# A hybrid retention and state-space layer: the first stage's weights, tiles and modulation in another order

## Chip, cores and metric

One Trainium2 chip, 8 cores. Each core runs the same program on one sample of the batch of 8, with no exchange between cores. The metric is the device time of the slowest core, in microseconds (us).

## What is computed

The layer is long; the change touches only its beginning. Cut to that, with `Dm` = 1024, 2048 latent tokens and 256 context tokens in each sample:

```python
mod_l = silu(c) @ w_mod + b_mod        # (8, 3072), own condition of each sample
mod_c = silu(c_ctx) @ w_mod + b_mod    # (3072,), the same for all
shift, scale, gate = split(mod, 3)
h = rmsnorm(tokens, norm_pre) * (1 + scale) + shift   # mod_l for latent, mod_c for context tokens
proj = h @ w_in                        # (tokens, 14400): retention, SSD, gates
# retention and SSD scans in both directions, merge of the branches, w_out
x_new = x + gate_l * rmsnorm(out, norm_post)
```

`w_mod` is 1024 x 3072 in float32 (12.6 MB), the tokens of a sample are 2304 x 1024 in float32 (9.4 MB).

## The kernel before, in words

The program has five stages, `stage_h`, `stage_r` (retention), `stage_p`, `stage_s` (SSD) and `stage_o` (output), each written out engine by engine as `on_sp`, `on_pe`, `on_act`, `on_dve`, `on_pool`. What stands in one engine's function runs there in the written order; between engines there are semaphores only (`ct.step` or `ct.dma` counts up, `ct.at` is waited for). After each stage `join` (L125) makes every engine wait until all engines but SP have drained.

`stage_h` (L151) makes `hT`, the normed, modulated tokens with the model dimension on the partitions: 8 chunks (`kc`) x 2304 tokens in bfloat16. It has two parts.

The modulation comes first. SP fetches small constants (L170 to L173; `rowsb`, L172, is the post norm's weight and the gate's bias, broadcast to 128 partitions, 1 MB) and then `w_mod` in twelve blocks of 256 columns (L177) into two buffers `wst`, a block only when TensorE has used the one two before. `scc` is silu of the sample's condition and of the context's, as 128 x 8 x 2. For each block TensorE makes the weights stationary, 128 x 128 at a time, and multiplies them with the two columns of `scc` (L195): the result stands in `ps_mod` as 24 columns of 128 values for each condition. The last four blocks (the gate) are also multiplied the other way, with `sccrep` (the condition repeated 128 times) stationary (L199), so that the gate stands as a row on all partitions. One float32 matmul is two records in the trace. VectorE then adds the bias (L233) and makes `sc1` = (1 + scale) * norm weight (L237), `shf` (L240) and the gate row `Gt` (L235, L242).

The tiles come second, 18 of 128 tokens (two of the context, sixteen latent), in three buffers `xt`, on the same SP queue behind all of `w_mod` (L182). ScalarE squares and sums a tile (L221) and takes the root (L223); VectorE takes the reciprocal (L247) and writes the normed tile as bfloat16 into `xb` (L251, two buffers); TensorE transposes its 8 chunks into one PSUM bank (L207, two banks in turn); VectorE reads them out in 8 operations that apply scale and shift (L254) into `hT`. VectorE takes the tiles one after another: `xb` of a tile, then the 8 operations of the same tile. When `xb` of tile 8 is there, the POOL queue fetches the first head's weights for `stage_r`, `wR`, in four transfers that convert from float32 to bfloat16 (L262). At its end SP stores `Gt` (L184) and fetches the rotation tables `ropet` (L186).

`stage_r` begins on TensorE with `k_context` (L354), which needs `wR` and `hT`; its constants `dlt`, `io` and `ko` are issued on SP after the join.

## Time and profile before

| what | us |
|---|---|
| median of 3 runs | 2521.85 |
| lowest, highest run | 2499.3, 2529.11 |
| profiled execution | 2415.92 |
| its span, slowest core | 2414.8 |
| spans of the eight cores | 2400.9 to 2414.8 |
| granted TensorE clock, mean | 0.90 of full |

The profiled execution is another execution than the three runs, and 4% shorter than their median; its rows are read as durations and as an order of events. Around its span lies 1.1 us. Of the span TensorE's matmuls are busy for 81%, VectorE 58%, ScalarE 44%, GpSimd 26%. PE means TensorE, PEld its weight loads, DVE VectorE, ACT ScalarE, POOL GpSimd, SP the queue of SyncE. The granted clock is a share of 2.4 GHz: 1.00 is 2.4, 0.50 is 1.2 GHz.

### The profile page before, as it was taken

To read this page: it belongs to the slowest core of one execution; us is meant where nothing else is said; L and a number is where in the kernel's file an instruction comes from. 1 tells how busy PE (TensorE), PEld (TensorE's weight loads), DVE (VectorE), ACT (ScalarE), POOL (GpSimd) and SP (SyncE) were. 2 spreads that over 40 slices of the span, in tenths; PEclk is the share of its full clock that TensorE was granted. 3 is DMA by queue.
4 is the path that set the end of the run, shared out by engine and by line. 5 is a ranking of instruction groups with operands and counts; after the bars stand their busy time and mean duration, and the time that the engine had idled before them with its cause. 6 is when DMAs were issued, how large, how long until landed. Compare 5 with 4: busy or idle time off the path is not lost.

```text
span 2414.8 us, 37514 instructions; the slowest of 8 cores (2400.9 to 2414.8 us)
## 1 busy us (share of the span) xinstructions
PE 1947.4 (81%) x11496; PEld 982.4 (41%) x11496; DVE 1396.4 (58%) x1891; ACT 1069.7 (44%) x1886; POOL 617.7 (26%) x616
## 2 busy tenths in 40 slices
PE   7827998989988557968788787869687738999996
PEld 7713444444433423434344343434344313444442
DVE  0163555445555357989889797979888821111125
ACT  0122535435353244655656564656556532323223
POOL 0001233333333213232322323232322200002225
PEclk9858999999999778979899897979899669999999
DMA  4472204113010222111111111111110055463142
GB/s 145 130 165 54 32 18 57 23 29 51 23 27 23 40 49 22 18 24 23 18 24 24 23 23 22 20 24 23 24 18 14 12 128 145 105 162 106 38 166 113
DMA packets 161920, 131.84 MB, mean 55 GB/s; under 512 B 40210, under 2 KB 152850, under 8 KB 161299
## 3 DMA queue, kind: packets, MB, share of 16 engines
q1 hardware_dynamic: 93090, 97.86, 12.9%
q0 software_dynamic: 68640, 31.59, 11.5%
q8 instruction: 101, 1.65, 0.3%
q14 instruction: 89, 0.73, 0.1%
HBM read 134.27 MB, written 26.74 MB: 67 GB/s over the span
## 4 chain that ended last, share of the span: by engine, by line
PE 58%; DVE 13%; issue 11%; ACT 8%; DMA 4%; POOL 3%; SPq 1%; DVEq 1%; ACTq 0%; POOLq 0%
PE ps_all L1087 9%; PE ps_all L1646 8%; PE ps_all L379 6%; PE ps_all L368 4%; PE ps_all L1638 4%; PE ps_all L1111 3%; PE ps_all L195 3%; PE ps_all L1109 3%; DVE s_acc L1381 2%; PE ps_all L1096 2%; DMA s_wst<-w_ret_o 2%; DVE s_Ms L1391 1%; DVE s_Tb L1435 1%; PE ps_all L401 1%; PE ps_all L1657 1%
## 5 line engine op out<-in xcount | busy, mean ns | idle before, releaser
L1381 DVE SCALAR_TENSOR_TENSOR s_acc<-s_raw,s_vecs,s_acc 128x2308 f32<-128x2308 f32 (+1 forms) x128 | 331.8, 2592 | 5.7 <-DVE s_acc L1378 0.5
L1087 PE MATMUL ps_all<-s_hT,s_wxS 128*128 128x512 bf16 (+1 forms) x1216 | 288.5, 391 | 35.7 <-POOLq L129 17.0
L1522 POOL TENSOR_TENSOR s_xwf<-s_XB,s_wall 128x256 bf16<-128x256 bf16 x136 | 156.2, 1149 | 451.9 <-PE ps_all L1192 451.7
L379 PE MATMUL ps_all<-s_wR,s_hT 128*128 128x512 bf16 x1088 | 255.5, 386 | 12.1 <-ACT s_Gs L543 11.8
L1646 PE MATMUL ps_all<-s_yB,s_wo 128*128 128x512 bf16 x1024 | 234.2, 382 | 22.9 <-ACT s_wo L1671 22.9
L1087 PEld LDWEIGHTS ps_all<-s_hT,s_wxS 128*128 128x128 bf16 x1216 | 122.5, 105 | 165.8 <-issue 64.6
L1257 ACT ACTIVATE s_Dec<-ps_all 128x512 f32<-128x512 f32 x256 | 147.2, 596 | 79.6 <-PE ps_all L1111 75.0
L1522 POOL TENSOR_TENSOR s_xwb<-s_XB,s_wall 128x256 bf16<-128x256 bf16 x136 | 104.8, 782 | 228.9 <-ACT s_XB L1312 148.5
L379 PEld LDWEIGHTS ps_all<-s_wR,s_hT 128*128 128x128 bf16 x1088 | 105.7, 99 | 136.0 <-issue 27.4
L1646 PEld LDWEIGHTS ps_all<-s_yB,s_wo 128*128 128x128 bf16 x1024 | 100.9, 99 | 146.7 <-issue 27.8
L1391 DVE TENSOR_TENSOR s_Ms<-ps_all,s_Dec 128x1024 bf16<-128x1024 f32 x128 | 155.6, 1216 | 0.4 <-issue 0.4
L1270 ACT ACTIVATE s_raw<-ps_all 128x512 f32<-128x512 f32 (+1 forms) x152 | 85.2, 561 | 126.4 <-PE ps_all L1087 126.1
L1638 PE MATMUL ps_all<-s_hT,s_wg 128*128 128x512 bf16 x512 | 124.3, 387 | 20.3 <-DMA s_wg<-w_in 11.6
L589 ACT ACTIVATE s_yn<-ps_all,s_nmr,s_rstd 128x512 f32<-128x512 f32 x64 | 46.3, 774 | 196.3 <-DVE s_nmr L711 196.3
L1708 DVE TENSOR_TENSOR s_mT<-ps_all,s_sg 128x512 bf16<-128x512 f32 x32 | 22.0, 691 | 191.4 <-PE ps_all L1646 160.7
L1096 PE MATMUL ps_all<-s_hT,s_wzS 128*128 128x512 bf16 x512 | 124.6, 391 | 3.1 <-issue 1.3
L368 PE MATMUL ps_all<-s_hT,s_wR 128*128 128x512 bf16 x512 | 121.6, 387 | 5.6 <-ACT s_KT L534 5.6
L1684 ACT ACTIVATE s_sg<-ps_all 128x512 f32<-128x512 f32 x64 | 37.6, 592 | 192.5 <-PE ps_all L1638 192.5
L677 DVE COPY s_yT<-ps_all 128x512 bf16<-128x512 bf16 x64 | 27.2, 424 | 150.4 <-PE ps_all L467 150.4
L1400 DVE TENSOR_TENSOR s_gi<-ps_all,s_ecs 128x512 bf16<-128x512 f32 x128 | 87.5, 684 | 38.5 <-PE ps_all L1134 38.0
L1712 DVE TENSOR_TENSOR s_tm<-ps_all,s_sg 128x512 f32<-128x512 f32 x32 | 22.0, 691 | 144.9 <-PE ps_all L1646 138.4
L1109 PE MATMUL ps_all<-s_negm,s_identb 128*128 128x512 bf16 x256 | 104.4, 408 | 0.9 <-ACT s_Dec L1257 0.8
(210 smaller groups left out, 3867.3 us busy)
## 6 DMA issues: line engine op xcount, KB each, us to landing
s_wst<-w_mod SPq DMA_DIRECT2D x12, 1024.0 KB, 5.2
s_xt<-x SPq DMA_DIRECT2D x16, 512.0 KB, 4.4
s_wR<-w_in POOLq DMA_DIRECT2D x8, 1024.0 KB, 12.3
yrT_scr<-s_yT SPq DMA_DIRECT2D x32, 256.0 KB, 2.4
s_wxS<-w_in POOLq DMA_DIRECT2D x32, 256.0 KB, 4.5
ysT_scr<-s_ysT SPq DMA_DIRECT2D x64, 128.0 KB, 1.9
s_yB<-yrT_scr SPq DMA_DIRECT2D x4, 2048.0 KB, 16.6
s_wst<-w_ret_o SPq DMA_DIRECT2D x32, 256.0 KB, 2.8
```

The source lines that it names most:

```text
L368: ins = pe.matmul(ps, lhsT=wR["kq".index(kind)][:, kc, t * 128:(t + 1) * 128], rhs=hT[:, kc, 256 + b * 512:768 + b * 512], start=(kc == 0) ...
L379: ins = pe.matmul(ps, lhsT=hT[:, kc, tt * 128:(tt + 1) * 128], rhs=wR[2 if kind == "v" else 3][:, kc, :], start=(kc == 0), stop=(kc == 7))
L1087: ins = pe.matmul(ps[:, 0:w], lhsT=wx[k % 2][:, kc, :], rhs=hT[:, kc, t0:t0 + w], start=(kc == 0), stop=(kc == 7))
L1096: ins = pe.matmul(ps, lhsT=wz[:, kc, fc * 128:(fc + 1) * 128], rhs=hT[:, kc, 256 + blk * 512:768 + blk * 512], start=(kc == 0), stop=(kc = ...
L1109: pe.matmul(bank(d), lhsT=identb[:], rhs=negm[:, d, :], start=True, stop=False)
L1257: act.activation(out=Dec[c % 2][:, d, :], in_=bank(d), func=AF.Exp).then_inc(*ct.step("Dec", g, c, d))
L1381: dve.scalar_tensor_tensor(out=acc[:, u:2308], in0=raw[k % 2][:, u + kk:2308 + kk], scalar=wk, in1=acc[:, u:2308], op0=ALU.mult, op1=ALU.a ...
L1391: dve.tensor_tensor(out=Ms[c % 2][:].rearrange("p d r i -> p (d r) i"), in0=bank(4)[:, 0:128].unsqueeze(1).broadcast_to([128, 8, 128]), in ...
L1400: dve.tensor_tensor(out=gi[c % 2][:].rearrange("p d (r q) -> p d r q", q=64), in0=bank(5).rearrange("p (d r q) -> p d r q", d=2, r=4), in1 ...
L1522: return pool.tensor_tensor(out=out[:].rearrange("p (r q) -> p r q", q=64), in0=XB[g % 2][:, t, 0:256].rearrange("p (r q) -> p r q", q=64) ...
L1638: ins = pe.matmul(bank(2 + u % 2), lhsT=wg[n % 2][:, kc, f * 128:(f + 1) * 128], rhs=hT[:, kc, 256 + tb * 512:256 + (tb + 1) * 512], start ...
L1646: ins = pe.matmul(bank(u % 2), lhsT=wo[n % 2][:, kc, f * 128:(f + 1) * 128], rhs=yB[:, tb, kc, :], start=(kc == 0), stop=(kc == 15))
```

## The change

In `stage_h` the modulation and the tiles are interleaved. One list, `order`, gives the order for SP and TensorE: block `w` 0, tile 0, block 1, tiles 1 and 2, block 2, tile 3, and so on, with three tiles to two blocks. `wst` gets four buffers, `xt` five. The matmul of a block is turned round: `scc`, two columns, is stationary, the block's 256 columns stream, and the result is two rows (`ps_row`, six banks). ScalarE copies the first 2048 columns of the rows out in four pieces (`rowm`), after tiles 4, 7, 10 and 13; behind block 9, TensorE turns them into columns with sixteen small matmuls against a 2 x 2 identity (`ps_col`). VectorE copies each transposed tile into `hT` as it is (`untouched`), one tile behind `xb`, and scale and shift are applied to `hT` in place (`modulate`): to the two context tiles and to twelve latent ones after tile 15, to the last four at the end. The gate is a row on one partition. `sccrep` and the broadcast `rowsb` are gone; `cct` is fetched first; `ropet` is issued ahead of the store of `Gt`. `on_pool` is unchanged. Other stages are unchanged.

```diff
-            wst = [sb("wst0_%d" % i, [128, 8, 256], F32, ph) for i in range(2)]
-            rowsb = sb("rowsb", [128, 2048], F32, ph)
-            Gt = sb("Gt0", [128, 1024], F32, ph)
+            wst = [sb("wst0_%d" % i, [128, 8, 256], F32, ph) for i in range(4)]
+            grow = sb("grow", [1, 2048], F32, ph)
+            Gt = sb("Gt0", [1, 1024], F32, ph)
...
-            sccrep = sb("sccrep", [128, 8, 128], F32, ph)
-            modv = sb("modv", [128, 24, 2], F32, ph)
-            xt = [sb("xt%d" % i, [128, 1024], F32, ph) for i in range(3)]
+            ident2 = sb("ident2", [2, 2], F32, ph)
+            rowm = sb("rowm", [2, 2048], F32, ph)
+            modv = sb("modv", [128, 16, 2], F32, ph)
...
-            ps_mod = bank(0)[:, 0:48]
-            ps_gate = bank(1, 2)
-            pst = [bank(3).bitcast(BF16), bank(4).bitcast(BF16)]
+
+            ps_row = ps_all[0:2, 0:3072]
+            ps_col = bank(0)[:, 0:32]
+            pst = [bank(6).bitcast(BF16), bank(7).bitcast(BF16)]
+
+            order = []
+            for u in range(12):
+                order.append(("w", u))
+                order += [("x", t) for t in range(u * 3 // 2, (u + 1) * 3 // 2)]
 
             def on_sp():
+                sp.dma_start(out=cct[:].rearrange("p a b -> p (a b)"), in_=cct_d[:, :]).then_inc(*ct.dma("cct", 0))
...
-                sp.dma_start(out=rowsb[:], in_=rows_d[0:1, 0:2048].partition_broadcast(128)).then_inc(*ct.dma("consts", 3))
-                sp.dma_start(out=cct[:].rearrange("p a b -> p (a b)"), in_=cct_d[:, :]).then_inc(*ct.dma("consts", 4))
-                for u in range(12):
-                    if u >= 2:
-                        sp.wait_ge(*ct.at("modmm", u - 2))
-                    sp.dma_start(out=wst[u % 2][:], in_=w_mod_v[:, :, u * 256:(u + 1) * 256]).then_inc(*ct.slot("wmod", u % 2, u))
-                for t in range(18):
-                    src = ctx_d[t * 128:(t + 1) * 128, :] if t < 2 else x_d[(t - 2) * 128:(t - 1) * 128, :]
-                    if t >= 3:
-                        sp.wait_ge(*ct.at("xb", t - 3))
-                    sp.dma_start(out=xt[t % 3][:], in_=src).then_inc(*ct.slot("xin", t % 3, t))
+                sp.dma_start(out=grow[:], in_=rows_d[0:1, 0:2048]).then_inc(*ct.dma("consts", 3))
+                sp.dma_start(out=ident2[:], in_=identf_d[0:2, 0:2]).then_inc(*ct.dma("consts", 4))
+                for kind, n in order:
+                    if kind == "w":
+                        if n >= 4:
+                            sp.wait_ge(*ct.at("modmm", n - 4))
+                        sp.dma_start(out=wst[n % 4][:], in_=w_mod_v[:, :, n * 256:(n + 1) * 256]).then_inc(*ct.slot("wmod", n % 4, n))
+                    else:
+                        src = ctx_d[n * 128:(n + 1) * 128, :] if n < 2 else x_d[(n - 2) * 128:(n - 1) * 128, :]
+                        if n >= 5:
+                            sp.wait_ge(*ct.at("xb", n - 5))
+                        sp.dma_start(out=xt[n % 5][:], in_=src).then_inc(*ct.slot("xin", n % 5, n))
+                for j in range(2):
+                    sp.dma_start(out=ropet[:, j, :], in_=ropet_d[:, j * NLAT:(j + 1) * NLAT]).then_inc(*ct.dma("ropet", j))
...
             def on_pe():
-                pe.wait_ge(*ct.at("sccrep", 0))
-                for u in range(12):
-                    pe.wait_ge(*ct.landed("wmod", u))
-                    for j in range(2):
-                        col = (u * 2 + j) * 2
+                pe.wait_ge(*ct.at("scc", 0))
+                pe.wait_ge(*ct.at("consts", 4))
+                for kind, n in order:
+                    if kind == "w":
+                        pe.wait_ge(*ct.landed("wmod", n))
                         for kc in range(8):
-                            ins = pe.matmul(ps_mod[:, col:col + 2], lhsT=wst[u % 2][:, kc, j * 128:(j + 1) * 128], rhs=scc[:, kc, :],
-                                            start=(kc == 0), stop=(kc == 7))
-                    if u >= 8:
+                            ins = pe.matmul(ps_row[:, n * 256:(n + 1) * 256], lhsT=scc[:, kc, :], rhs=wst[n % 4][:, kc, :], start=(kc == 0), stop=(kc == 7))
+                        ins.then_inc(*ct.step("modmm", n))
+                        if n == 9:
+                            pe.wait_ge(*ct.at("rowm", 3))
+                            for f in range(16):
+                                ins = pe.matmul(ps_col[:, 2 * f:2 * f + 2], lhsT=rowm[:, f * 128:(f + 1) * 128], rhs=ident2[:], start=True, stop=True)
+                            ins.then_inc(*ct.step("modcol", 0))
+                    else:
+                        pe.wait_ge(*ct.at("xb", n))
+                        if n >= 2:
+                            pe.wait_ge(*ct.at("hraw", n - 2))
                         for kc in range(8):
-                            ins = pe.matmul(ps_gate[:, (u - 8) * 256:(u - 7) * 256], lhsT=sccrep[:, kc, :], rhs=wst[u % 2][:, kc, :],
-                                            start=(kc == 0), stop=(kc == 7))
-                    ins.then_inc(*ct.step("modmm", u))
-                for t in range(18):
-                    pe.wait_ge(*ct.at("xb", t))
-                    if t >= 2:
-                        pe.wait_ge(*ct.at("hT", t - 2))
-                    for kc in range(8):
-                        ins = pe.transpose(pst[t % 2][:, kc * 128:(kc + 1) * 128], xb[t % 2][:, kc * 128:(kc + 1) * 128], identb[:])
-                    ins.then_inc(*ct.step("xtr", t))
+                            ins = pe.transpose(pst[n % 2][:, kc * 128:(kc + 1) * 128], xb[n % 2][:, kc * 128:(kc + 1) * 128], identb[:])
+                        ins.then_inc(*ct.step("xtr", n))
             def on_act():
...
+                    if t in (4, 7, 10, 13):
+                        q = (t - 4) // 3
+                        act.wait_ge(*ct.at("modmm", 2 * q + 1))
+                        act.activation(out=rowm[:, q * 512:(q + 1) * 512], in_=ps_row[:, q * 512:(q + 1) * 512], func=AF.Copy).then_inc(*ct.step("rowm", q))
             def on_dve():
+                def untouched(t):
+
+                    dve.wait_ge(*ct.at("xtr", t))
+                    dve.tensor_copy(out=hT[:, :, t * 128:(t + 1) * 128], in_=pst[t % 2].rearrange("p (k t) -> p k t", k=8)).then_inc(*ct.step("hraw", t))
+
+                def modulate(t0, t1):
+
+                    which = 1 if t0 < 2 else 0
+                    dve.wait_ge(*ct.at("hraw", t1 - 1))
+                    for kc in range(8):
+                        h = hT[:, kc, t0 * 128:t1 * 128]
+                        ins = dve.tensor_scalar(out=h, in0=h, scalar1=sc1[:, kc, which:which + 1], scalar2=shf[:, kc, which:which + 1], op0=ALU.mult, op1=ALU.add)
+                    ins.then_inc(*ct.step("hT", t0))
+
                 dve.wait_ge(*ct.at("nlg", 1))
...
                 for t in range(18):
...
-                    dve.tensor_scalar(out=xb[t % 2][:], in0=xt[t % 3][:], scalar1=rs[:, t:t + 1], scalar2=None, op0=ALU.mult).then_inc(*ct.step("xb", t))
-                    dve.wait_ge(*ct.at("xtr", t))
-                    for kc in range(8):
-                        ins = dve.tensor_scalar(out=hT[:, kc, t * 128:(t + 1) * 128], in0=pst[t % 2][:, kc * 128:(kc + 1) * 128],
-                                                scalar1=sc1[:, kc, which:which + 1], scalar2=shf[:, kc, which:which + 1], op0=ALU.mult, op1=ALU.add)
-                    ins.then_inc(*ct.step("hT", t))
+                    dve.tensor_scalar(out=xb[t % 2][:], in0=xt[t % 5][:], scalar1=rs[:, t:t + 1], scalar2=None, op0=ALU.mult).then_inc(*ct.step("xb", t))
+                    if t > 0:
+                        untouched(t - 1)
+                    if t == 16:
+                        dve.wait_ge(*ct.at("modcol", 0))
+                        dve.tensor_tensor(out=modv[:], in0=ps_col.rearrange("p (a b) -> p a b", b=2),
+                                          in1=vecs[:, V_BMOD:V_BMOD + 16].unsqueeze(2).broadcast_to([128, 16, 2]), op=ALU.add).then_inc(*ct.step("modv", 0))
+                        dve.wait_ge(*ct.at("modv", 0))
+                        dve.scalar_tensor_tensor(out=sc1[:], in0=modv[:, 8:16, :], scalar=1.0,
+                                                 in1=vecs[:, V_NPW:V_NPW + 8].unsqueeze(2).broadcast_to([128, 8, 2]),
+                                                 op0=ALU.add, op1=ALU.mult)
+                        dve.tensor_copy(out=shf[:], in_=modv[:, 0:8, :]).then_inc(*ct.step("shf", 0))
+                        dve.wait_ge(*ct.at("shf", 0))
+                        modulate(0, 2)
+                        modulate(2, 14)
+                untouched(17)
+                modulate(14, 18)
+                dve.wait_ge(*ct.at("modmm", 11))
+                dve.tensor_tensor(out=Gt[:], in0=ps_row[0:1, 2048:3072], in1=grow[:, 1024:2048], op=ALU.add).then_inc(*ct.step("gt", 0))
+                dve.wait_ge(*ct.at("gt", 0))
+                dve.tensor_tensor(out=Gt[:], in0=Gt[:], in1=grow[:, 0:1024], op=ALU.mult).then_inc(*ct.step("gt", 1))
```

TensorE at the end of the modulation, before (`wst_0` and `wst_1` are the weight buffers, `ps_all` all of PSUM):

```order
L195 MATMUL ps_all<-s_scc,s_wst_1 128x2 x16
L195 MATMUL ps_all<-s_scc,s_wst_0 128x2 x16
L199 MATMUL ps_all<-s_wst_0,s_sccrep 128x256 x8
L195 MATMUL ps_all<-s_scc,s_wst_1 128x2 x16
L199 MATMUL ps_all<-s_wst_1,s_sccrep 128x256 x8
L195 MATMUL ps_all<-s_scc,s_wst_0 128x2 x16
L199 MATMUL ps_all<-s_wst_0,s_sccrep 128x256 x8
L195 MATMUL ps_all<-s_scc,s_wst_1 128x2 x16
L199 MATMUL ps_all<-s_wst_1,s_sccrep 128x256 x8
L207 MATMUL ps_all<-s_identb,s_xb 128x128 x144
L354 MATMUL ps_all<-s_hT,s_wR 128x256 x16
```

TensorE from block 8 on, now:

```order
L204 MATMUL ps_all<-s_wst_0,s_scc 2x256 x8
L216 MATMUL ps_all<-s_identb,s_xb 128x128 x8
L204 MATMUL ps_all<-s_wst_1,s_scc 2x256 x8
L209 MATMUL ps_all<-s_ident,s_rowm 128x2 x16
L216 MATMUL ps_all<-s_identb,s_xb 128x128 x16
L204 MATMUL ps_all<-s_wst_2,s_scc 2x256 x8
L216 MATMUL ps_all<-s_identb,s_xb 128x128 x8
L204 MATMUL ps_all<-s_wst_3,s_scc 2x256 x8
L216 MATMUL ps_all<-s_identb,s_xb 128x128 x16
L382 MATMUL ps_all<-s_hT,s_wR 128x256 x16
```

The transposes (128x128), which stood together behind the last block, now stand one or two tiles at a time between blocks, and the matmuls with a result of 128x2 per 128 columns have given way to those of 2x256.

VectorE from the modulation's tables to the first tiles, before (`s_sc` is `sc1`):

```order
L233 TENSOR_TENSOR s_modv<-ps_all,s_vecs 128x48
L235 TENSOR_TENSOR s_Gt<-ps_all,s_rowsb 128x1024
L237 SCALAR_TENSOR_TENSOR s_sc<-s_modv,s_vecs 128x16
L240 COPY s_shf<-s_modv 128x16
L242 TENSOR_TENSOR s_Gt<-s_Gt,s_rowsb 128x1024
L247 RECIPROCAL s_rs<-s_rs 128x1
L251 TENSOR_SCALAR s_xb<-s_xt,s_rs 128x1024
L254 TENSOR_SCALAR s_hT<-ps_all,s_sc,s_shf 128x128 x8
L247 RECIPROCAL s_rs<-s_rs 128x1
```

VectorE at the end of the stage's tiles, now (from `xb` of tile 15 on):

```order
L260 RECIPROCAL s_rs<-s_rs 128x1
L264 TENSOR_SCALAR s_xb<-s_xt,s_rs 128x1024
L243 COPY s_hT<-ps_all 128x8x128
L269 TENSOR_TENSOR s_modv<-ps_all,s_vecs 128x32
L272 SCALAR_TENSOR_TENSOR s_sc<-s_modv,s_vecs 128x16
L275 COPY s_shf<-s_modv 128x16
L251 TENSOR_SCALAR s_hT<-s_hT,s_sc,s_shf 128x256 x8
L251 TENSOR_SCALAR s_hT<-s_hT,s_sc,s_shf 128x1536 x8
L260 RECIPROCAL s_rs<-s_rs 128x1
L264 TENSOR_SCALAR s_xb<-s_xt,s_rs 128x1024
L243 COPY s_hT<-ps_all 128x8x128 x2
L251 TENSOR_SCALAR s_hT<-s_hT,s_sc,s_shf 128x512 x8
```

The tables (`modv`, `sc1`, `shf`) moved from ahead of the first tile to behind the copy of tile 15, and 8 operations of 128 columns on each tile became one copy a tile and three groups of 8 in place.

## Rows read from the trace of the kernel before

**Rows 1.** The page: the chain that ended last, shares by engine.
```profile
PE 58%; DVE 13%; issue 11%; ACT 8%; DMA 4%; POOL 3%; SPq 1%; DVEq 1%; ACTq 0%; POOLq 0%
```

**Rows 2.** Stretch, length; busy PE, PEld, DVE, ACT, POOL; clock, DMA share, GB/s.
```profile
0.00:192.60 192.60, 108.11 (x592) 100.52 (x592) 56.92 (x188) 28.79 (x61) 4.00 (x9) 0.78 0.55 149
```

**Rows 3.** Waits in 0 to 200 us: total, times, longest.
```profile
POOL s_wR L262 <- DVE s_xb L251: 147.4, 1, 147.4
DVE s_modv L233 <- PE ps_all L199: 91.1, 1, 91.1
ACT s_junk L221 <- DMA s_xt<-ctx: 83.7, 1, 83.7
...
PE ps_all L207 <- DVE s_xb L251: 63.7, 18, 4.0
```

**Rows 4.** Timeline, TensorE in the modulation: start, us, operation, count.
```profile
17.68 61.57 PE L195 MATMUL ps_all<-s_scc,s_wst 128*128 128x2 f32 x288 [17.68 <-DMA s_wst<-w_mod]
...
79.11 5.47 PE L199 MATMUL ps_all<-s_wst,s_sccrep 128*128 128x256 f32 x16
...
87.91 3.70 PE L199 MATMUL ps_all<-s_wst,s_sccrep 128*128 128x256 f32 x16
...
102.60 5.39 PE L199 MATMUL ps_all<-s_wst,s_sccrep 128*128 128x256 f32 x16
```

**Rows 5.** Windows (same columns) around the end of the modulation.
```profile
96.00:100.00 4.00, 3.60 (x22) 2.97 (x20) 0.00 (x0) 0.00 (x0) 0.00 (x0) 1.00 1.02 334
...
116.00:120.00 4.00, 1.01 (x8) 0.77 (x8) 2.56 (x11) 1.35 (x3) 0.00 (x0) 0.50 0.58 130
```

**Rows 6.** Timeline of one tile, all engines.
```profile
115.00 0.15 DVE L247 RECIPROCAL s_rs<-s_rs 128x1 f32<-128x1 f32 x1
115.26 0.75 DVE L251 TENSOR_SCALAR s_xb<-s_xt,s_rs 128x1024 bf16<-128x1024 f32 x1
116.03 1.06 ACT L221 ACTIVATE s_junk<-s_xt 128x1024 bf16<-128x1024 f32 x1 [10.20 <-DMA s_xt<-x]
...
116.16 1.01 PE L207 MATMUL ps_all<-s_identb,s_xb 128*128 128x128 bf16 x8 [3.30 <-DVE s_xb L251]
...
117.27 0.20 ACT L223 ACTIVATE s_rs<-s_ss 128x1 f32<-128x1 f32 x1
117.28 2.11 DVE L254 TENSOR_SCALAR s_hT<-ps_all,s_sc,s_shf 128x128 bf16<-128x128 bf16 x8 [1.27 <-PE ps_all L207]
```

**Rows 7.** Timeline at the end of the stage.
```profile
190.03 2.11 DVE L254 TENSOR_SCALAR s_hT<-ps_all,s_sc,s_shf 128x128 bf16<-128x128 bf16 x8 [1.38 <-PE ps_all L207]
...
192.66 3.21 PE L354 MATMUL ps_all<-s_hT,s_wR 128*128 128x256 bf16 x16 [2.74 <-DVEq L129]
```

**Rows 8.** Transfers, 20 to 78 us (weights only).
```profile
q1 hardware_dynamic: 8320, 8.39, 44.9%
```

**Rows 9.** Transfers, 112 to 148 us (tiles only): queue; issues, KB each, us to landing.
```profile
q1 hardware_dynamic: 1152, 4.19, 37.6%
...
s_xt<-x SPq DMA_DIRECT2D x9, 512.0 KB, 4.2
```

**Rows 10.** Transfers, 148 to 192 us (tiles, `wR`, `ropet`).
```profile
q0 software_dynamic: 4160, 3.15, 55.8%
q1 hardware_dynamic: 1298, 5.77, 40.8%
...
s_xt<-x SPq DMA_DIRECT2D x6, 512.0 KB, 8.4
```

**Rows 11.** VectorE's groups by form, whole span: busy us, mean ns.
```profile
L1378 DVE TENSOR_SCALAR s_acc<-s_raw,s_vecs 128x2308 f32<-128x2308 f32 x24 | 34.4, 1432 | 24.5 <-ACT s_raw L1270 17.1 <-ACT s_BT L1282 3.7 <-ACT s_xsT L1282 3.7
L677 DVE COPY s_yT<-ps_all 128x512 bf16<-128x512 bf16 x64 | 27.2, 424 | 150.4 <-PE ps_all L467 150.4
...
L242 DVE TENSOR_TENSOR s_Gt<-s_Gt,s_rowsb 128x1024 f32<-128x1024 f32 x1 | 1.2, 1225 | 0.0
```

**Rows 12.** Line 199: duration ns min/median/max.
```profile
L199 PE MATMUL ps_all<-s_wst,s_sccrep x64: 379/379/774, 79.1 to 107.6; 128*128 128x256 f32 x64
```

23 lines of the change are left out of this document (4 added, 19 removed).

## The prediction

> **What bounds the kernel now.** I read the span first, then the stretch that the diff touches, then who waits there for whom, and last the transfers. The program is a row of stages with a join between them, so a stage that ends earlier moves everything behind it. Over the whole span TensorE holds 58% of the chain that ended last and VectorE 13% [rows 1]; no single engine bounds it. The change lies inside the first stage, which ends when the first matmul of the next one starts, at 192.66 us [rows 7]. In that stretch TensorE counts as busy for 108 of 192.6 us, VectorE for 57, ScalarE for 29, and the DMA engines for 0.55 of the time [rows 2]: nothing is full, the work is strung in a line. The waits say how. The table-building operations on VectorE wait 91.1 us for the modulation's matmuls; ScalarE waits 83.7 us for the first token tile, because the tile's transfers stand behind all of `w_mod` on the same queue; in the second half TensorE waits 63.7 us, in 18 pieces, for `xb` [rows 3]. So there is a first half (to 108 us) in which TensorE takes the modulation, and a second in which 18 tiles go round a loop of VectorE, TensorE, VectorE. One tile goes round from 115.00 to 117.28 + 2.11 = 119.39, 4.4 us [rows 6], and 18 of them are 79 us, nearly all of the second half.
>
> In the first half it isn't data that is short. The matmuls with two columns stream 288 records in 61.57 us, or 0.214 us each, and the next sixteen, with 256 columns, take 5.47, the sixteen after them 3.70 us [rows 4]. The full stretch to 79 us is therefore paid for loading 128 x 128 float32 weights for two columns of result.
>
> **The change, part by part.** It turns the matmul round (two columns of the condition are stationary, 256 weight columns stream), interleaves the twelve weight blocks and the eighteen tiles on the SP queue and on TensorE, copies tiles out of PSUM unmodulated, and modulates `hT` in place at the end. I price the three resources and take the one that is last.
>
> *TensorE.* A block is 8 matmuls, which are 16 records of 256 columns as in `L199`: 3.70 us at the full clock [rows 4]. Twelve are 44.4. The 18 groups of transposes at 1.01 [rows 6] are 18.2. The sixteen small matmuls that turn the two modulation rows into columns are 32 records, at 0.214 at most 6.8 (between nothing and that; I take the upper). Sum 69.4 us, against 108.1 busy before.
>
> *VectorE and ScalarE.* A tile now costs VectorE the reciprocal, `xb` and one copy. The first two are 1.0 us [rows 6]. The copy is 1024 elements; the nearest row is 0.424 us for 512 from PSUM [rows 11], so it lies between that and 1.2, the price of 1024 float32 elements [rows 11]; I take 0.8. 18 x 1.8 = 32 us, and ScalarE pays 18 x 1.45 = 26 us, from 116.03 to 117.47 [rows 6]. Both hide under the stream.
>
> *The transfers.* In the stretch with weights only, 8.39 MB, eight blocks, took 44.9% of 58 us: 26.0 us, 3.26 a block [rows 8]. With tiles only, 4.19 MB, eight tiles, took 37.6% of 36 us: 13.5, 1.69 a tile [rows 9]. `wR`, which the POOL queue fetches after `xb` of tile 8, took 55.8% of 44 us: 24.6 us for its four transfers [rows 10]. It moves with `xb` 8 from 147 us [rows 3] into the middle of the stream. Up to tile 16: 12 x 3.26 + 17 x 1.69 + 24.6 = 39.1 + 28.7 + 24.6 = 92.4 us. This is more than TensorE's 69.4, so **the transfers become the bound**. The 1 MB `rowsb` broadcast goes (its like costs 3.3 us), the small constants stay. The first matmul starts at 17.68 [rows 4] with `rowsb` and two weight blocks moved, some 10 us of transfer, so the queue really runs from about 7.5 us. Tile 16 lands at 7.5 + 92.4 = 100 us. The queue stays fed: four weight and five tile buffers let it run ahead, and each wait on SP is for work several blocks back.
>
> *The tail behind tile 16*, all on the path: ScalarE 1.45; reciprocal and `xb` 1.0; copy of tile 15, 0.8; three small operations, 0.2 each as the reciprocal's 0.15, 0.6; the modulation of the first 14 tiles; `xb` of tile 17, 1.0; to the end of its transposes 1.27 (116.01 to 117.28) [rows 6]; its copy 0.8; the modulation of the last four tiles; two operations for the gate of 1.225 each, 2.45 [rows 11]; and 0.52 from VectorE's last end to the next stage's first matmul [rows 7]. The trace of before has no bfloat16 `TENSOR_SCALAR` from SBUF to SBUF. The nearest rows are 0.753 us for 1024 float32 elements (`xb`) and 1.432 for 2308 [rows 6, 11], a slope of 0.53 ns an element. By that line 256, 512 and 1536 elements cost 0.35, 0.48 and 1.02, and eight of each 2.8, 3.9 and 8.2. Bounds: 24 operations at the smallest duration in the stage, 0.15, are 3.6 us (11 less); at 1.2 ns an element, the gate's pace, 22 (7 more). I take 14.9. The tail is 1.45 + 1.0 + 0.8 + 0.6 + 11.0 + 1.0 + 1.27 + 0.8 + 3.9 + 2.45 + 0.52 = 24.8 us.
>
> `xb` shows float32 into bfloat16 at 0.753 us for 1024 elements [rows 6]. The Trainium skill ("VectorE: DVE Perf Modes", section on the perf-mode tier table) says that `tensor_scalar` on bfloat16 data in SBUF runs at four elements a cycle, twice what it gives float32. No run so far shows it; by that page the 14.9 would be an estimated 7 to 8, and the stage some 7 us shorter.
>
> **Sum.** 100 + 24.8 = 124.8 us for the next stage's first matmul, against 192.66: 67.9 us less. The profiled execution took 2415.92 us (span 2414.8), so its like would take 2348. The runs shown have a median of 2521.85, 4% above it; what changes is bound by transfers and by VectorE, so I subtract the same 67.9 there and not a share: **2454 us**. Behind the join nothing is paid back: `wR`, issued near 45 us, and `ropet`, now ahead of the gate's store, have landed, and the wait for the small constants `dlt`, `io`, `ko` starts at the join as before.
>
> **Rivals.** *1. TensorE stays at the low clock and becomes the bound.* For it: the granted clock fell to 0.50 (1.2 GHz) after the modulation and stayed there through all transposes [rows 5], and the stream that now feeds TensorE leaves holes. Against it: in the first group of 256-column records the pace rose [rows 4], and an engine that is late has no holes. Price: a block 7.4, twelve 88.8, with transposes and small matmuls 113.8 us from 14.4 (17.68 less `rowsb`), so the last transposes end at 128; tile 15's at 118.8, and behind it 0.8 + 0.6 + 11.0 + 1.0 + 1.27 + 0.8 + 3.9 + 2.45 + 0.52 = 22.3: 141.1. Saved 51.5, 2470 us.
>
> *2. `wR` starves the stream.* For it: while `wR` ran, the SP queue moved 5.77 MB in 44 us, 131 GB/s, and a tile took 8.4 us to land [rows 10]. If the stream keeps that pace from tile 8 (7.5 + 6 x 3.26 + 9 x 1.69 = 42 us, `xb` 8 at 45), the 10.5 MB left to tile 16 need 80 us: 125, plus the tail 149.9. Saved 42.8, 2479. Against it: `wR` holds the engines for 24.6 us only, which the sum already has in it, and then the pace returns. The Trainium skill ("DMA: Bandwidth & Descriptors", section on queues, rings and completion order) has each DMA engine take turns between queues by the packet; by that rule the moved `wR` does delay weights and tiles, as this rival says, but the total of the sum stays, and the trace agrees: 8.4 us for a tile beside `wR`, 4.2 without it [rows 9, 10].
>
> *3. Slower than before.* With only two stationary columns the 256-column records don't follow each other closely: each of the 192 takes the longest single duration that `L199` shows, 0.774 us [rows 12]. Then the blocks are 148.6 us, with 18.2, 6.8 and 14.4 the last transposes end at 188.0, and 0.8 + 3.9 + 2.45 + 0.52 make 195.7: 3.0 us more, 2525. It decides from a pace of 0.758 us a record. Against it: sixteen such records took 3.70 us, 0.231 each [rows 4]; how many columns stand still is all that is new.
>
> **How the numbers follow.** Chances: forecast 0.72, rival 1 0.14, rival 2 0.10, rival 3 0.04. A difference of 2% (50 us), about what a measurement of this kernel can tell from no change, lies near rival 1. Faster by over 2%: 0.68 of the forecast's 0.72, 0.09 of rival 1, 0.02 of rival 2, together 0.79; within 2%: 0.04 + 0.05 + 0.08 + 0.02 = 0.19; slower 0.02. Low end: the cheap modulation (11) and, since the engines were counted at over 1.0 share with two queues at work, some 8 us of overlap, with the runs' own spread: 2430. High end: rivals 1 and 2 with it: 2482.
>
> **What would show it.** The profile after should have the first matmul of the next stage near 125 us; DMA share near 1 from 10 to 100 us; TensorE waiting mostly for weights or `xb`; groups of sixteen 256-column records near 3.7 us, not 7.4; eight in-place operations on 1536 elements near 1.0 us each; `wR` issued near 45 us. The prediction is wrong if the stage ends past 150 or before 105 us, if TensorE is busy throughout at 0.50, or if the next stage starts with a new wait.

## The result, and the profile after

The changed kernel takes 2349.12 us, the median of ten runs (2344.48 to 2353.06). The kernel before, run ten times, has a median of 2440.96 us (2411.4 to 2559.06). The ratio is 0.9688, 95% interval 0.9651 to 0.9725: faster. The forecast was 2454 us with a range of 2430 to 2482, so the time lies 105 us below the forecast and 81 us below the range. Executions of one kernel fall on a lower and an upper level: of the ten of the kernel before, the three known ahead (2499.3 to 2529.11) and one more (2559.06) stand on the upper one, the other six (2411.4 to 2441.79) and the profiled execution at 2415.92 us on the lower one, and every ratio in this document compares lower-level executions alone. The profiled execution of the changed kernel took 2348.65 us, its span is 2347.6 (core 5).

The chain of the page, by engine, has little to say about a stage that is 5% of the span; the share of DMA is up by one point against [rows 1]:

```profile
PE 55%; DVE 13%; issue 12%; ACT 8%; DMA 5%; SPq 3%; POOL 3%; DVEq 1%; ACTq 0%; POOLq 0%
```

TensorE of core 5 in the first stage, timeline (start, us, operation, count, idle before and its releaser). These rows answer to [rows 4] and [rows 7]:

```profile
11.85 5.70 PE L204 MATMUL ps_all<-s_wst,s_scc 128*2 128x256 f32 x16 [11.85 <-DMA s_wst<-w_mod]
...
18.03 3.62 PE L204 MATMUL ps_all<-s_wst,s_scc 128*2 128x256 f32 x16
...
65.07 6.38 PE L204 MATMUL ps_all<-s_wst,s_scc 128*2 128x256 f32 x16 [3.81 <-DMA s_wst<-w_mod]
...
76.03 6.03 PE L204 MATMUL ps_all<-s_wst,s_scc 128*2 128x256 f32 x16 [4.03 <-DMA s_wst<-w_mod]
81.98 4.85 PE L209 MATMUL ps_all<-s_ident,s_rowm 2*128 2x2 f32 x32
...
93.29 5.93 PE L204 MATMUL ps_all<-s_wst,s_scc 128*2 128x256 f32 x16 [4.64 <-DMA s_wst<-w_mod]
...
114.34 1.01 PE L216 MATMUL ps_all<-s_identb,s_xb 128*128 128x128 bf16 x8 [8.50 <-DVE s_xb L264]
121.88 3.36 PE L382 MATMUL ps_all<-s_hT,s_wR 128*128 128x256 bf16 x15 [6.53 <-DVEq L129]
```

The next stage's first matmul (`L382`) stands at 121.88 us where it stood at 192.66: 70.8 us earlier. Over the cores it is 120.3 to 122.4, against 186.3 to 201.1. Eight of the twelve blocks of sixteen 256-column records take 3.6 us, the first takes 5.70 and three behind 60 us take 5.9 to 6.4.

The windows (columns as in [rows 2] and [rows 5]) of the whole stage and of three stretches in it:

```profile
0.00:121.90 121.90, 69.42 (x369) 31.67 (x370) 39.84 (x85) 30.59 (x65) 4.47 (x9) 0.82 0.87 226
```

```profile
50.00:60.00 10.00, 6.95 (x42) 2.90 (x40) 3.86 (x8) 3.93 (x10) 2.51 (x3) 1.00 1.09 263
60.00:70.00 10.00, 5.86 (x20) 2.20 (x21) 2.06 (x5) 1.35 (x3) 0.00 (x0) 0.52 1.14 229
...
110.00:120.00 10.00, 1.01 (x8) 0.77 (x8) 8.95 (x19) 0.00 (x0) 0.00 (x0) 0.50 0.00 0
```

The DMA share, 0.55 before, is 0.87 over the stage and at or over 1.00 in every ten microseconds from 10 to 100. Behind 110 it is nothing, and there VectorE is busy for 8.95 of 10. The stage is transfers and then VectorE. The waits of 0 to 122 us say the same (total, times, longest), and answer to [rows 3]:

```profile
DVE s_rs L260 <- ACT s_rs L233: 65.1, 15, 9.8
ACT s_junk L231 <- DMA s_xt<-x: 60.6, 13, 13.0
POOL s_wR L290 <- DVE s_xb L264: 47.7, 1, 47.7
...
PE ps_all L204 <- DMA s_wst<-w_mod: 25.7, 6, 11.8
PE ps_all L216 <- DVE s_xb L264: 20.0, 11, 8.5
```

VectorE waits 65 us for ScalarE, ScalarE 61 us for tiles, TensorE 26 us for weight blocks (12 of them for the first). A tile, which landed 4.2 us after its issue [rows 9], now takes 15.2 in the page's list of DMA issues:

```profile
s_wst<-w_mod SPq DMA_DIRECT2D x12, 1024.0 KB, 14.2
s_xt<-x SPq DMA_DIRECT2D x16, 512.0 KB, 15.2
```

VectorE behind tile 16, which ScalarE took up at 102.35 us (timeline):

```profile
104.23 0.75 DVE L264 TENSOR_SCALAR s_xb<-s_xt,s_rs 128x1024 bf16<-128x1024 f32 x1 [0.18 <-DVE s_rs L260]
104.90 0.68 DVE L243 COPY s_hT<-ps_all 128x1024 bf16<-128x1024 bf16 x1
...
106.23 6.86 DVE L251 TENSOR_SCALAR s_hT<-s_hT,s_sc,s_shf 128x256 bf16<-128x256 bf16 x16 [0.18 <-DVE s_shf L275]
...
116.26 2.67 DVE L251 TENSOR_SCALAR s_hT<-s_hT,s_sc,s_shf 128x512 bf16<-128x512 bf16 x8
118.85 1.21 DVE L282 TENSOR_TENSOR s_Gt<-ps_all,s_grow 1x1024 f32<-1x1024 f32 x1
120.16 1.21 DVE L284 TENSOR_TENSOR s_Gt<-s_Gt,s_grow 1x1024 f32<-1x1024 f32 x1
```

The in-place modulation by form (groups: busy us, mean ns of one, idle before):

```profile
L251 DVE TENSOR_SCALAR s_hT<-s_hT,s_sc,s_shf 128x1536 bf16<-128x1536 bf16 x8 | 4.8, 673 | 0.0
L251 DVE TENSOR_SCALAR s_hT<-s_hT,s_sc,s_shf 128x512 bf16<-128x512 bf16 x8 | 2.7, 406 | 0.1
L251 DVE TENSOR_SCALAR s_hT<-s_hT,s_sc,s_shf 128x256 bf16<-128x256 bf16 x8 | 2.1, 340 | 0.2 <-DVE s_shf L275 0.2
```

### The profile page after: what moved, and what is told of

Same layout as the page of the kernel before. It is cut to its first block, busy times and chain, and to the rows that moved or that the text cites. A ratio compares the mean times of both kernels' runs of the same rounds, so it can differ in the third digit from the quotient of the medians.

```text
span 2347.6 us, 36974 instructions; the slowest of 8 cores (2332.4 to 2347.6 us)
## 1 busy us (share of the span) xinstructions
PE 1911.5 (81%) x11272; PEld 914.2 (39%) x11272; DVE 1377.9 (59%) x1788; ACT 1071.8 (46%) x1890; POOL 614.6 (26%) x616
## 4 chain that ended last, share of the span: by engine, by line
PE 55%; DVE 13%; issue 12%; ACT 8%; DMA 5%; SPq 3%; POOL 3%; DVEq 1%; ACTq 0%; POOLq 0%
PE ps_all L1115 9%; PE ps_all L1674 8%; PE ps_all L407 6%; PE ps_all L396 4%; PE ps_all L1666 4%; PE ps_all L1139 3%; PE ps_all L1137 3%; DVE s_acc L1409 3%; SPq L191 2%; PE ps_all L1124 2%; DMA s_xt<-x 2%; DVE s_Ms L1419 2%; DMA s_wst<-w_ret_o 2%; DVE s_Tb L1463 1%; PE ps_all L429 1%
## 5 line engine op out<-in xcount | busy, mean ns | idle before, releaser
L407 PE MATMUL ps_all<-s_wR,s_hT 128*128 128x512 bf16 x1088 | 255.4, 386 | 12.1 <-ACT s_Gs L571 11.9
L407 PEld LDWEIGHTS ps_all<-s_wR,s_hT 128*128 128x128 bf16 x1088 | 105.6, 99 | 136.2 <-issue 27.7
L1666 PE MATMUL ps_all<-s_hT,s_wg 128*128 128x512 bf16 x512 | 125.0, 388 | 22.4 <-DMA s_wg<-w_in 13.1
## 6 DMA issues: line engine op xcount, KB each, us to landing
s_xt<-x SPq DMA_DIRECT2D x16, 512.0 KB, 15.2
s_yB<-yrT_scr SPq DMA_DIRECT2D x4, 2048.0 KB, 18.2
```

The costliest lines, as they stand in the source:

```text
L407: ins = pe.matmul(ps, lhsT=hT[:, kc, tt * 128:(tt + 1) * 128], rhs=wR[2 if kind == "v" else 3][:, kc, :], start=(kc == 0), stop=(kc == 7))
L1666: ins = pe.matmul(bank(2 + u % 2), lhsT=wg[n % 2][:, kc, f * 128:(f + 1) * 128], rhs=hT[:, kc, 256 + tb * 512:256 + (tb + 1) * 512], start ...
```

## The experiments

Two landmarks are read on every core of every run, and their medians are given: S, the next stage's first matmul, and V, the first matmul of its v-projection. Before they are 192.7 and 218.3 us, after 121.2 and 144.7. "Ratio" is the time of a kernel over that of the kernel before, run beside it, with its 95% interval in brackets. From V to the stage's last projection it is 573 to 576 us in all kernels but two (the split with the earlier modulation, and the one without large weights beside the stream, whose later stages ran long), so V tells what the first stage is worth. Times from one core's rows are said to be so.

**The turned matmul alone.** The order, buffers and modulated copies of the kernel before, but the condition is stationary and the results are rows; with that go the copies of the rows, the sixteen small matmuls and the gate as one row on one partition, as in the change. The matmul:

```diff
-                    for j in range(2):
-                        col = (u * 2 + j) * 2
-                        for kc in range(8):
-                            ins = pe.matmul(ps_mod[:, col:col + 2], lhsT=wst[u % 2][:, kc, j * 128:(j + 1) * 128], rhs=scc[:, kc, :],
+                    for kc in range(8):
+                        ins = pe.matmul(ps_row[:, u * 256:(u + 1) * 256], lhsT=scc[:, kc, :], rhs=wst[u % 2][:, kc, :], start=(kc == 0), stop=(kc == 7))
```

> The kernel before with the turned matmul alone (condition stationary, 256 weight columns streaming, rows copied out and turned into columns behind block 9, gate as one row); order of blocks and tiles, two weight and three tile buffers, and the modulation out of PSUM as before. Theory (each part takes one half of the stage away, and the transfers bound what is left): the modulation shrinks from 91 us of TensorE to twelve blocks at about 4.6 us, set by two buffers and a landing of 5.2 us, so it ends near 70 instead of 108 us, and the 18 tiles still take 79 us behind it; first matmul of the next stage near 152 us (192.7 before, 121.9 after the change), 40 us less than before. Rival (the interleaving made the gain, the turned matmul is hidden anyway): within 10 us of before, at 183 or later.

Ratio 0.9844 (0.9797 to 0.9891), faster, S 159. About half of the change's gain in the stage, 34 of 71 us, but 7 us less than expected. With two buffers TensorE waits for weights between the pairs of blocks (core 7, TensorE's timeline):

```profile
26.71 8.51 PE L195 MATMUL ps_all<-s_wst,s_scc 128*2 128x256 f32 x32 [3.11 <-DMA s_wst<-w_mod]
37.16 7.07 PE L195 MATMUL ps_all<-s_wst,s_scc 128*2 128x256 f32 x32 [1.93 <-DMA s_wst<-w_mod]
47.65 9.97 PE L195 MATMUL ps_all<-s_wst,s_scc 128*2 128x256 f32 x32 [3.43 <-DMA s_wst<-w_mod]
```

A pair comes every 10.5 to 11.7 us once two buffers are in turn, and the modulation ends at 79 us where I had expected 70.

**The interleaving alone.** The changed kernel with the old matmuls (weights stationary, two columns) put back into the new order, and with them the old column layout of the result:

```diff
-                        for kc in range(8):
-                            ins = pe.matmul(ps_row[:, n * 256:(n + 1) * 256], lhsT=scc[:, kc, :], rhs=wst[n % 4][:, kc, :], start=(kc == 0), stop=(kc == 7))
+                        for j in range(2):
+                            col = (n * 2 + j) * 2
+                            for kc in range(8):
+                                ins = pe.matmul((ps_mod if n < 8 else ps_modg)[:, col:col + 2], lhsT=wst[n % 4][:, kc, j * 128:(j + 1) * 128], rhs=scc[:, kc, :],
+                                                start=(kc == 0), stop=(kc == 7))
```

> The changed kernel with the old matmuls (weights stationary, two columns streaming; the gate's blocks also against the repeated condition), everything else as changed. Theory: TensorE becomes the bound, since eight blocks at 6.9 us and four at 6.9 + 3.7 to 7.4, with 18 groups of transposes of 0.6 to 1.0, are 110 to 130 us from about 12 us; with the tail behind tile 15 the next stage's first matmul comes at 140 to 155 us, some 25 us later than with the turned matmul. Rival (transfers bound both alike): 122 us, as with the whole change.

Ratio 0.9739 (0.9688 to 0.9789), S 125, far earlier than I expected. TensorE of core 1 waits 12.1 us for the first weights and then has work until 117 us, but for one wait of 2.0 us for the last tile. TensorE's end and the transfers' end are nearly the same bound: 6.5 us behind its 117 the next stage starts on that core, while in the changed kernel the stream and VectorE's tail end the stage at 121. So the interleaving alone gives 67.5 us of the 71.5, the turned matmul alone 34, and on top of the interleaving the turned matmul gives 4.

**Projection weights late.** POOL fetches `wR` seven tiles later:

```diff
-                pool.wait_ge(*ct.at("xb", 8))
+                pool.wait_ge(*ct.at("xb", 15))
```

> The changed kernel with one number changed: the POOL queue fetches the next stage's weights after xb of tile 15 instead of tile 8. Theory (the transfers are the bound up to tile 16, and these weights take about 24.6 us of them): tile 16 lands near 78 instead of 101 us, the next stage's first matmul comes near 100 instead of 122 us, and the kernel takes about 20 us less than with the change, unless the next stage then waits for its weights, of which the first lands about 15 us after its issue. Rival (the stage is bound by the loop over the engines, the weights fit beside it): within 3 us of the change.

Ratio 0.9653 (0.9618 to 0.9689). On core 2 ScalarE takes up tile 16 at 80.28 and not at 102.44: 22.2 of the 24.6 us of `wR` that the sum has stood in the stream. VectorE ends at 99.3, yet S is 108.6, 9 us behind, where I had expected 100. Timelines of ScalarE, VectorE and TensorE and the DMA issues of that core, 75 to 112 us:

```profile
80.28 1.06 ACT L231 ACTIVATE s_junk<-s_xt 128x1024 bf16<-128x1024 f32 x1 [4.59 <-DMA s_xt<-x]
```

```profile
98.09 1.21 DVE L284 TENSOR_TENSOR s_Gt<-s_Gt,s_grow 1x1024 f32<-1x1024 f32 x1
```

```profile
108.66 3.57 PE L382 MATMUL ps_all<-s_hT,s_wR 128*128 128x256 bf16 x16 [15.38 <-POOLq L129]
```

```profile
s_wR<-w_in POOLq DMA_DIRECT2D x2, 1024.0 KB, 25.7
s_wR<-w_in POOLq DMA_DIRECT2D x2, 512.0 KB, 15.8
```

The releaser is no longer VectorE's drain but POOL's, which has had nothing to compute; its last transfer lands at about that time.

**Modulation earlier.** Tiles 0 to 13 are modulated behind tile 13, 14 and 15 behind tile 15, only 16 and 17 at the end; the rows are moved to SBUF and turned into columns one block sooner.

```diff
-                    if t == 16:
+                    if t == 14:
                         dve.wait_ge(*ct.at("modcol", 0))
...
+                    if t == 16:
+                        modulate(14, 16)
...
-                modulate(14, 18)
+                modulate(16, 18)
```

> The changed kernel with the tables and the modulation of the first 14 tiles placed after tile 13's copy instead of tile 15's (rows copied out after tiles 4, 7, 10 and 11, columns behind block 8), tiles 14 and 15 modulated after tile 15, 16 and 17 at the end. Theory (VectorE's tail behind the last tile is on the path): 6.9 us of in-place operations and 0.5 of tables move into VectorE's wait for tile 15 and 2.1 are added for tiles 14 and 15, 0.6 less at the end: next stage's first matmul near 116 instead of 122 us. Rival (TensorE's or ScalarE's last tile is what counts): unchanged within 1 us.

Ratio 0.9675 (0.9645 to 0.9705), S 115.3: the landmark came as expected, while the ratio alone doesn't tell the kernel from the changed one. The modulation ran in a pause in which VectorE otherwise waited for the stream, and 4.7 us of that pause were left (VectorE's timeline, core 1):

```profile
86.23 6.85 DVE L251 TENSOR_SCALAR s_hT<-s_hT,s_sc,s_shf 128x256 bf16<-128x256 bf16 x16 [0.18 <-DVE s_shf L275]
97.81 0.16 DVE L260 RECIPROCAL s_rs<-s_rs 128x1 f32<-128x1 f32 x1 [4.73 <-ACT s_rs L233]
```

**Projection weights split.** POOL fetches `wR[0]` and `wR[1]` as before; `wR[2]` and `wR[3]`, two thirds of the bytes, are issued behind the join.

```diff
-                for u in range(4):
+                for u in range(2):
                     c0 = (1024, 0, 2048, 4096)[u]
...
+                weights(0, 2)
+                weights(0, 3)
                 pool.memset(mhalf[:], -0.5)
```

> The changed kernel, with the last two of the four projection weights (the 128x8x512 halves, about two thirds of the bytes) issued by POOL as the first thing of the next stage, behind the join, and not beside the stream. Theory (transfers bound the first stage, VectorE's tail of 19.5 us follows): their share of the 24.6 us leaves the stream, 16.4 us, so ScalarE reaches tile 16 at 86 and the next stage's first matmul stands at 105.5 and not at 121.9; the v-projection needs the moved weights some 25 us later, when they have landed; ratio to before 0.962, 2333 us. Rival A (they are needed sooner, or they collide with the next stage's loads): the first matmul at 105.5 as well, but the span not shorter, ratio 0.969. Rival B (TensorE bounds the first stage beside the transfers, its 69.4 us at the low clock): the first matmul at 115 or later.

S 108.1, 13.1 us earlier of the 16.4; but V is 136.6, only 8.1 earlier. Ratio 0.9692 (0.9629 to 0.9755), no better than the changed kernel's within the intervals. From S to V it takes 28.5 us, against 23.5. Issues and ScalarE's and TensorE's timeline behind S, core 1:

```profile
s_ko<-ko SPq DMA_DIRECT2D x1, 2.0 KB, 7.3
```

```profile
116.56 0.72 ACT L546 ACTIVATE s_Th<-s_dlt,s_lg 128x512 f32<-128x512 f32 x1 [25.77 <-DMA s_ko<-ko]
```

```profile
122.52 12.72 PE L396 MATMUL ps_all<-s_hT,s_wR 128*128 128x512 bf16 x50 [8.59 <-ACT s_KT L562]
```

On core 1 of the changed kernel the 2 KB of `ko` land in 2.6 us and TensorE's wait for the first evicted k is 3.3; over the eight cores that wait is 3.3 to 4.8 there and 7.3 to 10.1 here. So rival A came true in its second form: the ratio is the 0.969 that it named, and what happened is a collision with the next stage's loads, a small one that ScalarE needs. In its first form it is out, as the v-projection doesn't wait for its weights, and so is rival B, as S is not 115 or later.

**Split and earlier modulation together.** The two diffs above in one kernel.

> The last edit and the earlier modulation (tiles 0 to 13 after tile 13) together. Theory: the two take their time from different parts, one from the transfers and one from VectorE's tail, so they add: the first matmul at 121.9 - 16.4 - 6.5 = 99; ratio 0.9595, 2327 us. Rival A (with the stream shorter VectorE has no idle time left in which the early modulation is free): the first matmul at 103 to 105, ratio as with the split alone. Rival B (the next stage waits for the moved weights): its first matmul at 99, ratio 0.965 or more.

S 105.6, V 134.3; ratio 0.9689 (0.96 to 0.9779), too wide to rank by time. The plain sum of the two (99) is refuted and rival A holds (103 to 105): with the shorter stream VectorE of core 5 waits for 2.2 us of transposes between tile 13's copy and its end and is otherwise busy, and modulating sooner only makes the later tiles wait.

**No large weights beside the stream.** The split's diff and that of the late weights: `wR[0]` and `wR[1]` behind `xb` 15, `wR[2]` and `wR[3]` behind the join.

> The kernel with the weights issued late (after tile 15), but only the first two of the four there; the other two behind the join. In that run VectorE had ended at 99.3 and the next stage's first matmul stood at 108.66, put down to POOL's drain. Theory (POOL's drain at the join lasts until POOL's own transfers have landed): the two small ones land by about 95, ahead of VectorE's end, so the next stage starts where VectorE ends, at 100; ratio 0.960, 2328 us. Rival (the rotation tables of 2 MB on SP's queue, or something else at the end of the stream, was what was waited for): the first matmul stays at 107 to 109.

S 99.5, as the theory has it and not the rival: the rotation tables were on SP's queue as before, and what changed is how much POOL still had under way at the join. The ratio (0.9743, 0.9669 to 0.9818) missed the 0.960 that I expected, and is too wide to rank the kernel. S to V is 29 us, as with the split.

**The split under the old matmuls.** The split's diff on the kernel with the interleaving alone.

> The split of the projection weights, on the kernel that has the new order but the old matmuls (weights stationary, 24 or more small ones a block). Theory (there TensorE is gapless from 12 to 117 and bounds the stage with its own 105 us, the transfers only a little below): the relief of the transfers gives nothing, the first matmul stays at 121 to 126, ratio 0.972 to 0.975; so the turned matmul, worth 4 us of the stage beside the unsplit weights, is worth 16 to 20 us beside the split. Rival (TensorE there was paced by the transfers as well): the first matmul at 107 to 112, ratio 0.966.

Ratio 0.9744 (0.9679 to 0.9809), S 123.3: relief of the transfers gives 2 us, near nothing. Windows of core 1:

```profile
12.00:60.00 48.00, 48.00 (x265) 48.00 (x265) 14.10 (x29) 17.45 (x37) 1.95 (x2) 1.00 1.01 300
60.00:120.00 60.00, 60.00 (x320) 55.33 (x321) 19.01 (x43) 8.05 (x18) 0.00 (x0) 0.86 0.56 151
```

TensorE is busy for all of 108 us while the DMA share falls to 0.56. With the turned matmul the same split stands at 108.1: the turned matmul is worth 15 us beside the split, where I had expected 16 to 20, and 4 beside the unsplit weights.

**Constants first.** The kernel with no large weights beside the stream, and one wait:

```diff
+                pool.wait_ge(*ct.at("rconst", 2))
                 weights(0, 2)
                 weights(0, 3)
```

> The kernel with no large projection weights beside the stream (the first two after tile 15, the other two behind the join), and one wait more: POOL issues those other two only when the next stage's three constants have landed. In the two runs with the split, the 2 KB load of ko landed 7.0 to 7.3 us after its issue and not 2.6 us, ScalarE and through it VectorE's rotation stood behind it, and TensorE waited 7.6 to 8.6 us for the first evicted k and not 3.3: from the stage's first matmul to the first of the v-projection it took 28.4 to 29 us and not 23.4. Theory (that load is slow because it shares the DMA engines with the 2 MB of weights): the first matmul at 99.5 as before, the v-projection's first at 123 (23.4 after), ratio 0.958 to 0.960, 2323 us. Rival (TensorE's v-projection then waits for its weights, which land about 19 us into the stage at best): its first matmul at 126 or later, ratio as in the runs without the wait.

**Everything.** That kernel with the diff of the earlier modulation.

> The last kernel with the earlier modulation as well (tiles 0 to 13 after tile 13). With the shorter stream VectorE has work from tile 13 on with hardly a pause, so most of the 7 us of modulation moves ahead of work that then waits for it. Theory: only the pauses that VectorE still has behind tile 14 are won, 2 us: the first matmul at 97.5, the v-projection's at 121, ratio 0.957 to 0.959. Rival (the two edits add as the plain sum has it, 6.5 us): the first matmul at 93, ratio 0.9565.

**The changed kernel beside them.** No edit; it ran with the last two on one chip.

> The changed kernel itself once more, beside the last two on the same chip, for a comparison in one set of runs. Its first run had ratio 0.9688 and its next stage's first matmul at 121.9; the same is expected here, so that the two kernels above stand 22 to 25 us, 1.0 per cent, below it.

The kernel with the wait: median 2324.53 us, ratio 0.961 (0.9597 to 0.9624), S 99.5, V 123.3; both landmarks came as expected, the ratio just above the 0.958 to 0.960. The changed kernel in the same set of runs: 0.9719 (0.9703 to 0.9736), above the 0.9688 expected, S 121.5, V 145.9. The difference, 1.1%, is 26 us of 2419, and V alone accounts for 22.6 of it. `ko` is back near its old landing time, and TensorE's wait for the first evicted k with it (3.1 to 4.7 over the cores; rows of core 1):

```profile
s_ko<-ko SPq DMA_DIRECT2D x1, 2.0 KB, 3.3
```

```profile
110.41 13.93 PE L396 MATMUL ps_all<-s_hT,s_wR 128*128 128x512 bf16 x56 [4.70 <-ACT s_KT L562]
124.27 5.99 PE L407 MATMUL ps_all<-s_wR,s_hT 128*128 128x512 bf16 x27
```

The v-projection (L407) doesn't wait for its weights, against the rival. With the earlier modulation on top S is 98.6 and V 123.5, ratio 0.9614 (0.9599 to 0.963): 0.9 us where I expected 2, and nothing of it at V. The intervals don't tell the two apart, so the simpler one is taken as the best kernel of this study; it is faster than both the kernel before and the change.

## Why the prediction was wrong, and where it was right

**The step that failed** is the last of the sum: "The runs shown have a median of 2521.85 ... so I subtract the same 67.9 there". Made against its own execution the sum gave 2348 us, and 2349.12 was measured. The base was off by 106 us, the saving of the profiled pair by 67.9 - 67.3 = 0.6. I had both numbers, 4% apart, and no reason why the next runs should be like the three; a range from 2430 left the lower level out, though it was the one that I had a whole trace of. A range that covered either base would have begun at 2324, the 2430 less the 106. The direction and its chances don't hang on this: 67.9 us are 2.7% of one base and 2.8% of the other. That the saving came out within 0.6 us is partly luck, since two misses behind it cancel: the stage gained 2.9 us more than the sum had (core 5), and later stages gave some of the gain back, of which the sum had nothing.

**The transfers as the bound**: shown. The DMA share is 1.00 or more from 10 to 100 us, and with `wR` out of the stream tile 16 came 22 us sooner, where the sum has 24.6 for it. ScalarE took up tile 16 at 102.35, forecast 100. `wR` was issued at 48.4, forecast near 45.

**TensorE's sum** came out at 69.42 us busy for 69.4 by luck, as its misses cancel: the twelve blocks took 52.9 and not 44.4, since four of them took 5.7 to 6.4 us, the transposes 12.4 and not 18.2, since most groups took the 0.61 us of the higher clock and not the 1.01 of [rows 6] (granted clock 0.50 in [rows 5]), and the small matmuls 4.85, where the sum took the upper bound of 6.8.

**The tail** was 19.5 us and not 24.8. The term that was mis-sized is the in-place modulation: 4.8 + 2.7 + 2.1 = 9.6 us where I took 14.9 from the slope of float32 rows. From 256 to 1536 elements it is 333 ns for 1280 elements, 0.26 ns an element, half of the float32 slope of 0.53. The Trainium skill ("VectorE: DVE Perf Modes", section on the perf-mode tier table) has bfloat16 `tensor_scalar` in SBUF at four elements a cycle and float32 at half that; this trace agrees with the ratio. The estimate of 7 to 8 us by that page of the Trainium skill was 2 us short, since halving the 14.9 also halved the part of an operation that doesn't grow with its length. Here that part is 0.27 us of each duration (0.340 at 256 elements less 256 x 0.26 ns), some 0.2 of it on the path, since one operation starts before the last has ended: the three groups take 0.27, 0.33 and 0.60 us an operation. The copy took 0.68 (forecast 0.8).

**The stage** in all: 121.88 for 124.8, 2.9 us early, 2.4 late at tile 16 and 5.3 early in the tail.

**"Behind the join nothing is paid back"** missed in both directions. By the medians over the cores the program was 71.5 us ahead at S, 73.6 at V (from S to V it takes 23.5 us where it took 25.6), 75.7 at the first projection of the state-space stage (861.6 to 785.9), 68.8 at the first matmul of the last stage (1956.3 to 1887.5) and 66.4 at the last one. So some 9 us were given back late in the program, and some 4 gained early; the span of the slowest core is 67.2 shorter. The second trace of the changed kernel shows the same (74.1 us ahead at that projection, 67.9 at the last stage's first matmul, 65.3 at the end), and so does the best kernel of this study: 98.7 us ahead at that projection, 92.5 at the last stage's first matmul. Some seven of the nine go between these two points, the rest in the last stage. What takes them wasn't tested and stays open.

**Rival 1** (TensorE at the low clock) didn't come to pass, but its ground is there: the granted clock of the windows is 0.50 to 0.91 behind 60 us, and the three blocks of about 6 us there each stand behind a wait of 3.8 to 4.6 us for their weights (6.38 us behind 3.81 in the rows above). So the slow blocks come where the transfers are late anyway. **Rival 2** (`wR` starves the stream) had the mechanism right and the price wrong: a tile takes 15.2 us to land, but the total doesn't grow, and the loss is what the sum had, 22 of its 24.6 us by the late weights. **Rival 3** is out: the 192 records took 52.9 us, 0.276 each, and not 0.774.

**What the two-column matmuls were paid for.** The prediction says that the stretch to 79 us is paid for loading 128 x 128 weights for two columns. The trace of before speaks against it. Nine blocks took 61.57 us there, 6.84 each, but the next ones, the same 32 records between groups of 256-column matmuls, took 3.63 (TensorE's timeline, core 1 of before; 3.63 on seven cores, 4.40 on one):

```profile
84.42 3.63 PE L195 MATMUL ps_all<-s_scc,s_wst 128*128 128x2 f32 x32
```

The kernel with the interleaving alone shows it beside the transposes (TensorE's timeline, core 1):

```profile
67.10 1.01 PE L220 MATMUL ps_all<-s_identb,s_xb 128*128 128x128 bf16 x8
67.90 6.93 PE L208 MATMUL ps_all<-s_scc,s_wst 128*128 128x2 f32 x32
...
83.15 6.10 PE L212 MATMUL ps_all<-s_wst,s_sccrep 128*128 128x256 f32 x16
89.08 0.61 PE L220 MATMUL ps_all<-s_identb,s_xb 128*128 128x128 bf16 x8
...
97.50 3.69 PE L208 MATMUL ps_all<-s_scc,s_wst 128*128 128x2 f32 x32
```

Eight transposes take 1.01 us there as long as a block takes 6.93, and 0.61 once it takes 3.69; in the changed kernel 1.01 is their time at a granted clock of 0.50 and 0.61 at 1.00. The pace rises inside the first group of 256-column matmuls, on all eight cores of the three kernels with the old matmuls. The windows say 1.00 for the stretch ahead of it as well, but the first clock record of the trace of before stands near 83 us on core 1, and where there is no record the column counts 1.00. So by its pace TensorE ran the two-column matmuls at the lower of its two levels. At the higher one a block costs the same either way round (3.63 to 3.69 against 3.62), and what the turned matmul gives is that TensorE gets there sooner, behind its first block (5.70, then 3.62), besides the second pass over the gate's blocks that it saves. No run changes the clock alone, so this is read from rows and not tested. The sum didn't need the reading, as it took 3.70 a block from [rows 4].

My expectation for the interleaving alone missed by two terms. TensorE's work was 105 us and not 110 to 130, since its last three blocks take 3.69 us of two-column matmuls and not 6.9, and it ends at 117. And only 6.5 us stand between that end and the next stage where I had 13 to 18, since VectorE's first group of in-place modulation ran beside TensorE's last block. The turned matmul is the half of the change that looks like the gain in the profile before (61.57 us of [rows 4]), and it gives least once the other is in.

## What to carry to other kernels

Make the sum against the execution whose trace it was made from, and when the runs shown lie at another level, let the range hold both. When loads and matmuls are interleaved, add up every transfer that the new order brings into the stretch, those of other engines' queues too: here two thirds of a weight load that nobody needs until 23 us into the next stage were the cheapest to move out. Where one instruction has two durations in a trace, find out what changed between them before you say what it is paid for. And where a stage ends in a join, look at what the first instructions behind it load; a large transfer issued there should stand behind the few kilobytes that everyone waits for.

## What the runs showed of the hardware

POOL's drain at the join ended about when the transfers that POOL had issued had landed: with four `wR` in flight the next stage waited 9 us for an engine that had nothing to compute (S 108.6, VectorE's end at 99.3), and with only the two small ones it didn't (S 99.5). That a POOL drain waits for landings, and not for something else that POOL's queue does with a transfer, is argued from these two runs and wasn't tried by itself.

A load of 2 KB took 5.4 to 10.0 us to land beside 2 MB on the other queue (eight cores of the four kernels with the split and no wait, medians 7.7 to 8.0), and 2.6 to 2.9 in the changed kernel. The two loads of 256 KB just ahead of it took 2.6 to 2.9 us in the changed kernel and 2.7 to 5.9 beside the 2 MB, with medians of 3.0 to 4.2. With POOL's wait for it, the small load landed in 2.5 to 3.3. That the small load, which was issued last, suffers most is measured; why isn't.
